# First expert rows by a one-hot product, and the work between attention and the experts in another order

## The diff under test

The router takes the raw residual: the norm's gain is multiplied into `rw` once, its reciprocal root is applied to the logits, and the logits are made transposed and turned back. The rank products are single-pass. Expert 0's rows are not gathered but come transposed out of a product of `hn` with a one-hot matrix (`first_rows`). Places, gates and the dense gates are worked out for all four token tiles in one batch, and they, the lists of experts 1 and 2 and the table of tiles move between the chunks of expert 0. The up bias is split during attention (units 10 to 13 of 16) and copied to its place by a DMA. The down bias is a single-pass product with the high and low parts of gates and bias stacked over 96 partitions, run within expert 0's second half of chunks, that is beside the up product of expert 1. Buffers, banks and semaphores follow. The core of the diff:

```diff
+    sp.wait_ge(conv_sum, 1)
+    for part in range(4):
+        sp.dma_start(b_raw[part * E:(part + 1) * E, :], b_gate_up).then_inc(braw_loaded, 16)
...
-            sp.wait_ge(xg_loaded, 16)
+            sp.wait_ge(bhl_moved, 16)
...
+        small(gffn_k, norm_ffn_g.rearrange("(k p) -> p k", p=P))
...
+    pool.dma_start(b_hl[:, :], b_split[:, :]).then_inc(bhl_moved, 16)
...
     pool.wait_ge(slot0_ready, 1)
-    gather(0, slot0_i[:, 0:1])
-    scatter_rows(0)
-    scatter_rows(1)
     gather(1, slot0_i[:, 1:2])
-    scatter_rows(2)
-    scatter_rows(3)
+    for t in range(T):
+        scatter_rows(t)
...
+        pool.wait_ge(bias_dn_added, t + 1)
+        pool.dma_start(out[t * P:(t + 1) * P, :], h1[:, t, :]).then_inc(out_stored, 16)
...
+    def bias_high():
+        act.wait_ge(bhl_one, 1)
+        nc.scalar.activation(b_split[:, :], b_raw[:, :], ACT.Copy).then_inc(bhl_hi, 1)
...
+    def logits_out(t):
+        act.wait_ge(lgT_done, t + 1)
+        if t >= 1:
+            act.wait_ge(logits_done, t)
+        nc.scalar.activation(lgT[:, :], bank(LOGITS[t])[0:E, 0:P], ACT.Copy).then_inc(lgT_evac, 1)
...
-        link(TT(lg[:, t, :], bank(LOGITS[t])[:, 0:E], rb[:, :], ALU.add))
+        link(STT(out=lg[:, t, :], in0=bank(LOGITS[t])[:, P:P + E], scalar=rstd2[:, t:t + 1], in1=rb[:, :],
+                 op0=ALU.mult, op1=ALU.add))
...
-        COPY(mask[:, t, 1:3, :], mask[:, t, 0:1, :].to_broadcast([P, 2, E])).then_inc(mask_ready, 1)
...
+        COPY(mask_r[:, t, :], mask[:, t, 0, :]).then_inc(mask_ready, 1)
+        COPY(mask[:, t, 1:3, :], mask[:, t, 0:1, :].to_broadcast([P, 2, E])).then_inc(mask_copied, 1)
...
         dve.wait_ge(rank_done, t + 1)
         if t == 0:
             dve.wait_ge(e96_ready, 2)
-        link(STT(out=rank0[:, t, 0:AHEAD], in0=bank(RANKS[t])[:, 0:AHEAD], scalar=1.0, in1=mask[:, t, 0, 0:AHEAD],
-                 op0=ALU.add, op1=ALU.mult))
-        for e in range(AHEAD):
-            TS(sel0[:, t, e, :], slot_no[:, :], rank0[:, t, e:e + 1], None, ALU.is_equal).then_inc(sel0_ready, 1)
...
+        link(TT(pos[:, t, :], bank(RANKS[t])[:, 0:E], row_e[:, :], ALU.add))
+        TS(sel_rows[:, t, :], place_no[:, 0, :], pos[:, t, 0:1], mask[:, t, 0, 0:1], ALU.is_equal,
+           ALU.mult).then_inc(rows_chosen, 1)
+
+    def next_lists():
+        for t in range(T):
+            for e in range(1, AHEAD):
+                TS(sel0[:, t, e - 1, :], place_no[:, e, :], pos[:, t, e:e + 1], mask[:, t, 0, e:e + 1], ALU.is_equal,
+                   ALU.mult).then_inc(sel0_ready, 1)
+
+    def place():
+
+        link(TT(prod[:, :, :, :], onehj[:, :, :, :], pos[:, :, :].unsqueeze(2).to_broadcast([P, T, TOPK, E]), ALU.mult))
+        link(nc.vector.tensor_reduce(out=gates[:, :, 12:16], in_=prod[:, :, :, :], axis=AX.X, op=ALU.add))
+        link(COPY(dest[:, :, :], gates[:, :, 12:16]))
+        dve.wait_ge(gate_exp, T)
+        link(nc.vector.reciprocal(gates[:, :, 6:7], gates[:, :, 5:6]))
+        dve.wait_ge(payload_made, 1)
+        TT(payload[:, :, :, 1].bitcast(F32), gates[:, :, 0:4], gates[:, :, 6:7].to_broadcast([P, T, TOPK]),
+           ALU.mult).then_inc(pay_ready, 1)
+
+    def dense_gates():
...
+        dve.wait_ge(pay_ready, 1)
+        link(TT(prod[:, :, :, :], onehj[:, :, :, :],
+                payload[:, :, :, 1].bitcast(F32).unsqueeze(3).to_broadcast([P, T, TOPK, E]), ALU.mult))
+        link(nc.vector.tensor_reduce(out=mask[:, :, 0, :], in_=prod[:, :, :, :].rearrange("p t j e -> p t e j"),
+                                     axis=AX.X, op=ALU.add))
+        COPY(mask[:, :, 1:3, :], mask[:, :, 0:1, :].to_broadcast([P, T, 2, E])).then_inc(gd_ready, 1)
+
+    def down_bias_low():
+        dve.wait_ge(bdn_hi, 1)
+        low = slice(2 * E, 3 * E)
+        TT(b_dhl[low, :], b_dn[low, :], b_dhl[low, :].bitcast(F32), ALU.subtract).then_inc(bdn_ready, 1)
+
+    def gate_low():
+        dve.wait_ge(gate_hi, 1)
+        low = slice(E, 2 * E)
+        TT(gate_hl[low, :, :], bank(4)[low, :].rearrange("p (t c) -> p t c", t=T),
+           gate_hl[low, :, :].bitcast(F32), ALU.subtract).then_inc(gate_ready, 1)
...
+    def add_down_bias(t):
+        dve.wait_ge(bias_dn_done, t + 1)
+        TT(h1[:, t, :], bank(4, 2), h1[:, t, :], ALU.add).then_inc(bias_dn_added, 1)
...
+    add_rest(3)
     choose(0)
-    add_rest(3)
-    place(0)
     normalise(3)
-    first_slot(0)
-    dense_gates(0)
+    position(0)
     choose(1)
-    place(1)
-    first_slot(1)
-    dense_gates(1)
+    position(1)
     choose(2)
-    place(2)
-    first_slot(2)
+    position(2)
     choose(3)
-    first_slot(3)
-    place(3)
+    position(3)
+    lo_item(0, 0)
+    split_xgT(0)
+    lo_item(0, 1)
+    next_lists()
+    lo_item(0, 2)
     dve.wait_ge(slot0_done, 1)
-    TS(slot0_i[:, 0:AHEAD], bank(1)[:, 496:496 + AHEAD], float(NOWHERE), None, ALU.add).then_inc(slot0_ready, 1)
...
+            if first:
+                add_down_bias(k - 4)
...
+    lo_item(0, 3)
+    flags()
+    lo_item(0, 4)
+    place()
     places()
-    lo_item(0, 0)
+    lo_item(0, 5)
     items()
-    lo_item(0, 1)
...
+    dense_gates()
+    lo_item(0, 6)
+    pick(0, sel_up, sel_up_ready, None)
+    down_bias_low()
+    lo_item(0, 7)
     lo_item(0, UP + 0)
+    gate_low()
     clip(0)
-    for t in range(T):
-        dve.wait_ge(bias_dn_done, t + 1)
-        TT(h1[:, t, :], bank(4 + 2 * (t % 2), 2), h1[:, t, :], ALU.add).then_inc(bias_dn_added, 1)
     split_xgT(1)
     lo_item(0, UP + 1)
...
+    def turn_h1(t):
+        pe.wait_ge(h1_done, t + 1)
...
-            ins = MM(bank(LOGITS[t])[:, 0:E], hnT[:, t % 2, k * P:(k + 1) * P], rw[:, k, :],
+            ins = MM(bank(LOGITS[t])[0:E, 0:P], rw[:, k, :], hnT[:, t % 2, k * P:(k + 1) * P],
                      start=(k == 0), stop=(k == KT - 1))
-        ins.then_inc(logits_done, 1)
+        ins.then_inc(lgT_done, 1)
+
+    def turn_lg(t):
+        pe.wait_ge(lgT_evac, t + 1)
+        nc.tensor.transpose(bank(LOGITS[t])[:, P:P + E], lgT[:, :], ident[0:E, 0:E]).then_inc(logits_done, 1)
...
-            MM(bank(RANKS[t])[:, 0:E], ones[:, :], mask[:, s, 0, :], start=(s == 0), stop=False)
+            MM(bank(RANKS[t])[:, 0:E], ones_r[:, :], mask_r[:, s, :], start=(s == 0), stop=False)
         pe.wait_ge(mask_ready, t + 1)
-        MM(bank(RANKS[t])[:, 0:E], tri[:, :], mask[:, t, 0, :], start=(t == 0), stop=True).then_inc(rank_done, 1)
+        MM(bank(RANKS[t])[:, 0:E], tri_r[:, :], mask_r[:, t, :], start=(t == 0), stop=True).then_inc(rank_done, 1)
...
+    def first_rows(t):
+
+        pe.wait_ge(rows_chosen, t + 1)
+        pe.wait_ge(hn_ready, t + 1)
+        if t == 0:
+            pe.wait_ge(h1_done, T)
+        for half in range(2):
+            for k in range(4):
+                d = (half * 4 + k) * P
+                ins = MM(bank(6 + half)[:, k * P:(k + 1) * P], hn[:, t, d:d + P], sel_rows[:, t, :],
+                         start=(t == 0 and k == 0), stop=(t == T - 1 and k == 3))
+            if t == T - 1:
+                ins.then_inc(xgT_done, 1)
...
+    turn_h1(0)
     out_rows(2)
     logits(0)
-    turn_hn(1)
+    turn_h1(1)
     out_rows(3)
+    turn_lg(0)
+    turn_h1(2)
+    logits(1)
+    turn_h1(3)
+    turn_lg(1)
     ranks(0)
-    logits(1)
-    turn_hn(2)
-    turn_hn(3)
-    ranks(1)
     logits(2)
     logits(3)
-    first_slots_of(0)
-    first_slots_of(1)
+    turn_lg(2)
+    first_rows(0)
+    turn_lg(3)
+    ranks(1)
+    first_rows(1)
     ranks(2)
-    first_slots_of(2)
+    first_rows(2)
     ranks(3)
-    first_slots_of(3)
-
...
+    first_rows(3)
+    def counts():
+        pe.wait_ge(mask_copied, T)
...
+    def turn_gates():
+        pe.wait_ge(gd_ready, 1)
+        for t in range(T):
...
-        o = 4 + 2 * (t % 2)
-        if t >= 2:
-            pe.wait_ge(bias_dn_added, t - 1)
+        if t == 0:
+            pe.wait_ge(bdn_ready, 1)
+            pe.wait_ge(gate_ready, 1)
+            pe.wait_ge(items_ready, 1)
+        else:
+            pe.wait_ge(bias_dn_added, t)
         for n in range(2):
-            ins = MM(bank(o + n), gateT[:, t, :], b_dn[:, n * 512:(n + 1) * 512], start=True, stop=True)
+            ins = MM(bank(4 + n), gate_hl[:, t, :], b_dhl[:, n * 512:(n + 1) * 512], start=True, stop=True)
         ins.then_inc(bias_dn_done, 1)
...
+            if first and 3 <= k < 3 + T:
+                bias_down(k - 3)
...
-    pe.wait_ge(items_ready, 1)
-    pe.wait_ge(gdT_evac, 1)
-    transpose_xg(0)
     pe.wait_ge(xgT_ready, 2)
     for k in range(UP):
         use_up(0, k, k)
-    pe.wait_ge(bhl_ready, 2)
+        if k == 1:
+            for t in range(T):
+                first_slots_of(t)
+        if k == 2:
+            counts()
+        if k == 3:
+            prefix()
+        if k == 4:
+            item_table()
+        if k == 6:
+            turn_gates()
+    pe.wait_ge(bhl_moved, 16)
     bias_up(0)
-    for t in range(T):
-        bias_down(t)
-    pe.wait_ge(bias_dn_added, T)
+    pe.wait_ge(items_ready, 1)
     transpose_xg(1)
```

(251 more changed lines are left out.)

76 lines of the change are left out of this document (28 added, 48 removed).

## What the kernel has to compute

```python
h = h + mixed @ w_out
hn = rms_norm(h, norm_ffn_g)                       # h * rstd * g
logits = (hn @ router_w) + router_b                # 32 experts
top_vals, top_idx = lax.top_k(logits, 4)
gates = softmax(top_vals)
# every (token, choice) is put into its expert's rows, in token order
gu = x_of_expert @ w_gate_up[e] + b_gate_up[e]     # 1024 -> 2048
gate, lin = minimum(gu[:, 0::2], 7), clip(gu[:, 1::2], -7, 7)
act = gate * sigmoid(1.702 * gate) * (lin + 1)
y[token] += gates * (act @ w_down[e] + b_down[e])  # 1024 -> 1024
```

## Baseline

| | |
|---|---|
| time, median of 3 (lowest to highest) | 1484.97 us (1484.72 to 1485.69) |
| the profiled execution's own time | 1486.37 us |
| its span | 1484.7 us |
| busy: TensorE, its weight loads | 1418.3 us (96%), 1143.8 us |
| busy: VectorE, ScalarE, GpSimd | 1235.6, 1006.7, 264.8 us |
| mean granted TensorE clock | 0.966 of full |

### Its profile

The page is one execution under the profiler, slowest core; times in us unless marked ns, Lnnn a source line. Parts: engine busy times, 40 slices in busy tenths (PEclk is TensorE's granted clock), DMA queues, the critical chain, the costliest instruction groups (busy, mean ns, idle before and its releaser), DMA issues.

```text
span 1484.7 us, 20096 instructions
## 1 busy us (share of the span) xinstructions
PE 1418.3 (96%) x6498; PEld 1143.8 (77%) x6498; DVE 1235.6 (83%) x1074; ACT 1006.7 (68%) x1014; POOL 264.8 (18%) x280
## 2 busy tenths in 40 slices
PE   6998969879999999999999999999999999999995
PEld 4887447766888888888888888888888888888884
DVE  4688665566999999999989999999999999989994
ACT  5248265443777777777777777777777777777773
POOL 3000000054011112211211111122221122221111
PEclk9999979867999999999999999999999999999998
DMA  7412003658999999999999999999999999999971
GB/s 242 151 55 85 1 1 126 240 132 284 353 380 364 380 381 368 369 377 372 373 364 373 371 364 371 384 358 369 386 358 382 370 357 369 377 374 369 367 292 21
DMA packets 96842, 445.74 MB, mean 300 GB/s; under 512 B 14895, under 2 KB 19007, under 8 KB 63920
## 3 DMA queue, kind: packets, MB, share of 16 engines
q1 hardware_dynamic: 82752, 421.82, 75.2%
q0 software_dynamic: 11392, 17.61, 5.0%
q10 hardware_dynamic: 2672, 5.99, 1.3%
HBM read 439.96 MB, written 22.43 MB: 311 GB/s over the span
## 4 chain that ended last, share of the span: by engine, by line
PE 93%; DVE 3%; ACT 1%; DMA 1%; issue 1%; SPq 0%; POOL 0%; ACTq 0%; POOLq 0%; DVEq 0%
PE psum L1318 27%; PE psum L1319 27%; PE psum L1320 27%; PE psum L1609 2%; PE psum L1403 2%; PE psum L1618 2%; PE psum L1635 1%; DMA ring<-in_w_in 1%; PE psum L1644 1%; PE psum L1538 1%; PE psum L1476 1%; PE psum L1417 0%; DVE wlo L1215 0%; PE psum L1436 0%; PE psum L1556 0%
## 5 line engine op out<-in xcount | busy, mean ns | idle before, releaser
L1215 DVE TENSOR_TENSOR wlo<-ring,whi 128x2048 fp32r<-128x2048 f32 x384 | 871.6, 2290 | 109.7 <-ACT whi L783 105.9
L783 ACT ACTIVATE whi<-ring 128x2048 fp32r<-128x2048 f32 x384 | 737.2, 1920 | 195.0 <-PE psum L1320 195.0
L1318 PE MATMUL psum<-whi,xT_hi 128*128 128x512 f32 x1024 | 403.6, 394 | 6.2 <-DVE wlo L1215 3.4
L1319 PE MATMUL psum<-whi,xT_lo 128*128 128x512 f32 x1024 | 400.5, 391 | 0.0
L1320 PE MATMUL psum<-wlo,xT_hi 128*128 128x512 f32 x1024 | 400.3, 391 | 0.0
L1318 PEld LDWEIGHTS psum<-whi,xT_hi 128*128 128x128 f32 x1024 | 193.6, 189 | 46.7 <-DVE wlo L1215 3.8
L1320 PEld LDWEIGHTS psum<-wlo,xT_hi 128*128 128x128 f32 x1024 | 193.5, 189 | 40.5
L1319 PEld LDWEIGHTS psum<-whi,xT_lo 128*128 128x128 f32 x1024 | 193.6, 189 | 39.1
L1318 PE MATMUL psum<-whi,aT_hi 128*128 128x512 f32 x512 | 202.0, 395 | 1.9 <-ACT y_sb L809 1.9
L1320 PE MATMUL psum<-wlo,aT_hi 128*128 128x512 f32 x512 | 199.6, 390 | 0.0
L1319 PE MATMUL psum<-whi,aT_lo 128*128 128x512 f32 x512 | 199.5, 390 | 0.0
(11 more groups left out here) (241 smaller groups left out, 1356.4 us busy)
## 6 DMA issues: line engine op xcount, KB each, us to landing
ring<-in_w_gate_up SPq DMA_DIRECT2D x256, 1024.0 KB, 7.6
ring<-in_w_down SPq DMA_DIRECT2D x128, 1024.0 KB, 7.0
ring<-in_w_in SPq DMA_DIRECT2D x10, 1024.0 KB, 11.3
ring<-in_w_out SPq DMA_DIRECT2D x4, 1024.0 KB, 4.9
h<-in_x SPq DMA_DIRECT2D x4, 512.0 KB, 5.7
hn_rows<-hn ACTq DMA_DIRECT2D x4, 512.0 KB, 3.2
out<-h ACTq DMA_DIRECT2D x4, 512.0 KB, 8.2
bias_rows<-rows_st SPq DMA_DIRECT2D x1, 1280.0 KB, 4.8
```

The lines of the kernel that those rows point to most:

```text
L783: nc.scalar.activation(whi[:, hi_of(number), :], ring[:, slot(number), :], ACT.Copy).then_inc(hi_ready, 1)
L1215: TT(wlo[:, slot(number), :], ring[:, slot(number), :], whi[:, hi_of(number), :].bitcast(F32), ALU.subtract).then_inc(lo_ready, 1)
L1318: MM(o, s_hi, m_hi, start=first, stop=False)
L1319: MM(o, s_lo, m_hi, start=False, stop=False)
```

## Timing with the edit

New time over old: 0.9878, so faster.

The changed kernel takes 1467.26 us (median of 4, 1465.9 to 1468.58) against 1485.11 us before (median of 4, 1484.72 to 1485.69): a ratio of 0.9878, 95% interval 0.9862 to 0.9893.

A forecast was written before the change was run, and what follows sets the result against it. The prediction took a serial VectorE-TensorE chain between attention and experts as the bound, with TensorE busy without a gap behind it. Gains 17 + 5 less 3 and 1 give 18 us, so 1467 us, range 1459 to 1475.

The forecast's parts named there:

- the sum: Whole kernel: gains of 17 and 5 us less 3 and 1 us given back, 18 us, hence 1467 us.
- the bridge: From last residual add to expert 1's first matmul: serial VectorE-TensorE chain, 36.9 and 43.7 us; its savings stay saved.
- The first stretch: Last residual add to expert 0's first matmul: from 36.9 to about 20 us, a gain of 17.
- four serial rounds of choose, rank and position: In the first stretch: these remain on the chain, an estimate of 3.7 us each.
- 2 us of one-hot product: End of the first stretch: the last eight one-hot matmuls, at 0.21 us each, about 2 us.
- 1.5 us of split: End of the first stretch: the split of expert 0's rows, 1.5 us.
- The second stretch: Expert 0's first matmul to expert 1's: 9.46 us of down bias leave; about 38 instead of 43.7 us, gain 5.
- the tail behind expert 0's up product: End of the second stretch: bias, sigmoid, clip and transposes of expert 1, about 10 us allowed.
- The chunks with VectorE's moved work: In the second stretch: seven low parts at 2.29 us and some 12 us of moved small work; 28 us forecast.
- The way to slower that was feared: Expert 0 and attention: moved VectorE work starves TensorE, its clock falls, costing over 22 us, about 1490; slower 0.04.
- The give-back: Expert 1's up product: four adds of 1.23 us and 2 us of single-pass matmuls lengthen it by about 3 us.
- The up bias's split in attention: In attention: two subtractions of 2.3 us on VectorE, with 12 of 20 us free, cost 1 us.

## Review

### Why the sum was right, and which of its terms were not

The change made the kernel 1.2% faster, 17.8 us. Two causes stand out: expert 0's first product no longer waits for a list, a gather and transposes, nor for the table of tiles and the dense gates, and the down bias no longer stands between the products of experts 0 and 1. Each was taken back by itself, on the changed kernel with one gather issued earlier (1465.1 us). With expert 0's rows gathered again, and table and gates left where the change put them, the kernel took 1478.2 us, 13.0 more; with the down bias back between the products it took 1474.1 us, 9.0 more.

The 13.0 us are not the gain against the kernel before. About 4 us are of that run's making, as the lists of three experts stood together behind the last rank (5.3 us, before 1.4). And in the kernel before the gathered rows had landed at 314.3 us, while the transposes began at 315.5, behind the table and the gates. By that trace, moving these two alone would have gained about 1.2 us; they and the rows had to leave the chain together. What the one-hot product gains with table and gates left in their old place was not run.

- **Where the bound lies.** The prediction took the bridge between attention and the experts for a serial chain, and the loop over experts for full, so that what the bridge saves stays saved. The trace agrees: from the transposes of expert 1's activation on both kernels need the same time to the end, 1068.3 and 1068.4 us.
- **The first stretch, from the last residual add to expert 0's first matmul,** was forecast to fall from 36.9 to 20 us; it fell to 20.85. The terms named for it, four serial rounds of choose, rank and position at 3.7 us, 2 us of one-hot product and 1.5 us of split, add up to 18.3 and not to 20. The rounds took 17.0 us and not 14.8: the last two 3.0 each, the first two 5.2 and 5.7, as the router's products of the last two tiles (3.7 us) stand in the second. What follows the last rank took 3.9 us where 3.5 were forecast. About half of the 16.0 us came from the rounds (from the add to the last rank 24.9 us before, 17.0 after) and half from what follows the last rank (12.0 and 3.9 us). What the rounds are worth was not run by itself.
- **The second stretch, from expert 0's first matmul to expert 1's,** was forecast to fall from 43.7 to 38 us; it fell to 34.1. The step that failed is the tail behind expert 0's up product: about 10 us were allowed for bias, sigmoid, clip and transposes, and the trace has 4.1 (335.21 to 339.28). The chain of before showed it: of the 14.8 us behind its up product 10.8 were the down bias with its last add, so 4.0 were left for the rest. The chunks with VectorE's moved work took 30.0 us where 28 were forecast and 28.9 were needed before. So the gain is 10.7 us from the tail less 1.1 in the chunks. The way to slower that was feared, that this work starves TensorE until its clock falls, did not come: the granted clock was 1.00.
- **What was left out: the clock.** TensorE's granted clock was 0.58 of full in the first stretch before and 0.81 in the second, where it stood idle between short pieces of work; after the change it is 1.00 in both. With an add between any two, the down-bias product took 1.24 us at a granted clock of 0.50, and 0.63 us inside a stream of matmuls. The Trainium skill, "TensorE: Matmul & The Clock Gate" (Part 1: The HAM clock gate), has just two rates, full when the engine has been busy and half after idling, and the trace agrees with the factor of two. How much of the 17.8 us is the clock's was not run by itself.
- **The give-back: one term about right, one left out.** The prediction charged 3 us to the down bias's adds and matmuls inside expert 1's up product. That stretch grew by 0.7 us and the next by 4.8, and 1.5 of these 4.8 go with the same work: VectorE is behind there (28.8 busy of 30.4 us), and with the adds put back between the products that stretch took 28.75 us, against 28.92 before the change. So the term measured 2.2. Left out were the other 3.3 us, the late gather of expert 2's rows. Before and after, 16 list writes stand ahead of it on GpSimd's queue. Before, they were through at 347.6 us and TensorE came for the rows at 388.1. After the change the writes begin later and the experts earlier: the writes were through at 352.8, the gather was issued at 353.1 and landed 15.5 us later, and TensorE, there at 365.6, waited 3.0 us and went on at the lower clock. With the gather issued after 8 writes the wait was gone and the stretch 3.3 us shorter. The wait depends on how the transfer falls: with the same queue order, in the run with most of the up bias's low part left out, the gather landed after 11.2 us, in time. The 16 small writes held the queue from 321.75 to 353.08 us, 2.0 us each. The Trainium skill, "DMA: Bandwidth & Descriptors" (SWDGE vs HWDGE vs iDMA), says that descriptors of DMAs issued from GpSimd are worked out by software there; the trace fits this but does not show what the 2.0 us are made of.
- **The up bias's split in attention** was forecast to cost 1 us, as VectorE is busy 8 of 20 us there. It cost 1.7 to 3.2: with the low part made small, the way through the rest of attention and the output projection was 71.1 us, as before the change, and 72.8 to 74.3 us with the full split, one profile of each kernel. In the changed kernel the row maximum behind one of the subtractions starts at 236.74 us, at the end of that subtraction (2.29 us from 234.43). That this delay is what the other engines then wait for was not traced further.

So the total was met by luck, by errors that cancel: about 5 us too little gained in the second stretch, 1 us too much in the first, and some 4 us too little given back.

### What to carry to other kernels

Where an engine waits for a list, a gather and a transpose of data that already lies on chip, a product with a one-hot matrix gives the same rows transposed in one step; here 3.9 us follow the last rank, against 12.0 in the kernel before and 15.7 with the gather alone put back. Look first at what else ends at the same time: here a table and the dense gates, done 1.2 us after the rows had landed, had to move as well. Small products that alternate with an add cost twice here, by the serial rounds and by the lower clock in which they run, so they belong inside a stream of large matmuls. When work behind a queue of small DMAs is to start earlier, look at what stands behind them in the same queue; and look at an engine's idle share only together with who waits for it next.

### What the runs showed of the hardware beyond what was expected

A gather of 128 rows landed 4.3 us after its issue in the kernel before (expert 0's rows) and after 5.5 us with the rows of expert 0 gathered again (DMA share 0.62 in that stretch); expert 2's rows took 11.2 and 15.5 us (share about 1.0). So the lead that a gather from GpSimd needs is to be measured under load.

The same wait did not always bring the clock down. Near the end of the run TensorE waits 1.9 us for ScalarE to copy a result out (`y_sb`) in the changed kernel and in the one with the gather issued earlier. Behind it the clock stayed full in the first and was 0.66 of full in the second over 5 us from 1438.8 us on, and the rest of the run took 1068.4 and 1069.8 us.

Profiles of kernels that are equal up to that point placed the last residual add 2.6 us apart (282.85 to 285.49), which is more than some of the effects looked for; the way between two events of one profile was the sharper measure.
